# Token-first output products, fillers on TensorE and a re-ordered RWKV input in a float32 network of two blocks

**Trace summary.** How to read it: one execution, slowest core, us unless ns; L and a number is a source line. 1 busy time by engine, 2 the same in 40 slices (tenths; PEclk the granted TensorE clock), 3 DMA queues, 4 the chain that set the end, 5 groups by cost and what they waited for, 6 DMA issues and landing times.

```text
span 2189.1 us, 38908 instructions
## 1 busy us (share of the span) xinstructions
PE 2123.8 (97%) x13508; PEld 1805.0 (82%) x13508; DVE 1520.9 (69%) x2388; ACT 1152.3 (53%) x1986; POOL 352.7 (16%) x449
## 2 busy tenths in 40 slices
PE   8999999999999999999999999999999899899998
PEld 7888788888888788888887978887888678768886
DVE  6666966667667866666667757667766777777666
ACT  5445754545546655455455445456554544345445
POOL 1111111112111111122110001111211112301111
PEclk9999999999999999999999999999999999999999
DMA  6555435555555245556556545556555441115653
GB/s 249 201 184 182 131 127 201 183 190 177 188 196 185 98 155 201 189 167 200 183 191 231 174 154 192 191 184 234 185 182 198 147 137 50 61 68 193 199 184 121
DMA packets 104110, 375.53 MB, mean 172 GB/s; under 512 B 11696, under 2 KB 12208, under 8 KB 104016
## 3 DMA queue, kind: packets, MB, share of 16 engines
q1 hardware_dynamic: 104016, 374.24, 50.9%
HBM read 373.15 MB, written 1.05 MB: 171 GB/s over the span
## 4 chain that ended last, share of the span: by engine, by line
PE 86%; DVE 7%; ACT 4%; issue 1%; POOL 1%; DMA 1%; SPq 0%; DVEq 0%; ACTq 0%; POOLq 0%
PE bank L844 27%; PE bank L848 14%; PE bank L187 13%; PE bank L188 13%; PE bank L189 13%; DVE w_lo L181 2%; ACT act L463 1%; DVE act L568 1%; ACT work L425 1%; DVE x L553 1%; DMA work<-pt_dram 1%; PE bank L1114 1%; PE bank L2063 1%; ACT w_hi L174 1%; PE bank L2046 0%
## 5 line engine op out<-in xcount | busy, mean ns | idle before, releaser
L844 PE MATMUL bank<-act,w_hi 128*128 128x512 f32 x2816 | 708.3, 394 | 2.2 <-ACT w_hi L174 1.1
L844 PEld LDWEIGHTS bank<-act,w_hi 128*128 128x128 f32 x2816 | 518.0, 189 | 106.3 <-DVE act L568 3.3
L758 DVE TENSOR_TENSOR w_lo<-raw,w_hi 128x1024 fp32r<-128x1024 f32 x432 | 502.8, 1219 | 3.3
L749 ACT ACTIVATE w_hi<-raw 128x1024 fp32r<-128x1024 f32 x432 | 425.0, 1050 | 2.4
L848 PEld LDWEIGHTS bank<-act,w_lo 128*128 128x128 f32 x2816 | 384.8, 191 | 27.9
L848 PE MATMUL bank<-act,w_lo 128*128 128x256 f32 x2816 | 392.9, 282 | 0.0
L814 DVE TENSOR_TENSOR work<-bank,work 128x256 f32<-128x256 f32 x176 | 74.7, 424 | 386.4 <-ACT work L776 386.4
L181 DVE TENSOR_TENSOR w_lo<-raw,w_hi 128x1024 fp32r<-128x1024 f32 x248 | 294.6, 1219 | 64.3 <-ACT w_hi L174 64.2
L791 POOL TENSOR_TENSOR work<-work,rb 128x256 f32<-128x256 f32 x176 | 129.6, 737 | 1045.5 <-DVE work L811 1043.6
L187 PE MATMUL bank<-w_hi,g_hi 128*128 128x512 f32 x704 | 277.0, 393 | 0.9 <-DVE w_lo L181 0.3
L188 PE MATMUL bank<-w_lo,g_hi 128*128 128x512 f32 x704 | 275.9, 392 | 0.0
(11 more groups left out here) (278 smaller groups left out, 2219.6 us busy)
## 6 DMA issues: line engine op xcount, KB each, us to landing
raw<-w_dram SPq DMA_DIRECT2D x680, 512.0 KB, 4.4
work<-rows_dram SPq DMA_DIRECT2D x13, 512.0 KB, 6.0
work<-rrows_dram SPq DMA_DIRECT2D x5, 512.0 KB, 3.2
x<-x_dram SPq DMA_DIRECT2D x2, 512.0 KB, 4.0
out<-x SPq DMA_DIRECT2D x4, 256.0 KB, 2.1
work<-g_dram SPq DMA_DIRECT2D x1, 640.0 KB, 10.1
work<-dist_dram SPq DMA_DIRECT2D x2, 256.0 KB, 5.0
work<-ws_dram SPq DMA_DIRECT2D x1, 512.0 KB, 7.8
```

What stands on the lines that cost most here:

```text
L749: nc.scalar.activation(c.w_hi[:, n % RING, :], c.raw[:, n % RING, :], ACT.Copy).then_inc(c.hi_ready, 1)
L758: nc.vector.tensor_tensor(c.w_lo[:, n % RING, :], c.raw[:, n % RING, :], c.w_hi[:, n % RING, :].bitcast(F32), ALU.subtract).then_inc(c.lo_ ...
L844: nc.tensor.matmul(bank[:, :], c.w_hi[:, slot(m), k * P:(k + 1) * P], c.act[:, k, :, :], start=k == 0, stop=False)
```

**Old kernel.**

| | before |
|---|---|
| median of 3 runs | 2191.53 us (2188.96 to 2194.19) |
| profiled execution: its own time | 2190.98 us |
| its span in the trace | 2189.1 us |
| mean granted TensorE clock | 0.991 |
| TensorE busy | 2123.8 us, 97% |
| VectorE busy | 1520.9 us, 69% |
| ScalarE busy | 1152.3 us, 53% |
| GpSimd busy | 352.7 us, 16% |
| chain of waits that ended last | TensorE 86%, VectorE 7%, ScalarE 4% |

**Task.**

```python
# first block, twice (l = 0, 1)
x = x + 0.5 * swiglu_ffn(rms_norm(x, ffn1_norm[l]), ...)
x = x + concat([conv, pool, differential attention], -1) @ w_out[l]
x = x + 0.5 * swiglu_ffn(rms_norm(x, ffn2_norm[l]), ...)
x = rms_norm(x, post_norm[l])
# second block, twice (i = 0, 1; the mixer is a gMLP, then RWKV-7)
h = h + 0.5 * rms_norm_2(swiglu(rms_norm_2(h, g[0]), ffn_w13[i, 0], ffn_w2[i, 0]), g[1])
h = h + rms_norm_2(mixer(rms_norm_2(h, g[2])), g[3])
h = h + 0.5 * rms_norm_2(swiglu(rms_norm_2(h, g[4]), ffn_w13[i, 1], ffn_w2[i, 1]), g[5])
gate = jax.nn.sigmoid(rms_norm_2(h, g[6]) @ ple_w_gate[i])
h = h + rms_norm_2(gate * (p[i] @ ple_w_proj[i]), g[7])
```

**Modification.** Projections and the gated stage after the second feed-forward take the last four units' products for one token tile, then the other. The first token is squared, added and transposed during the second token's products, the last quarter is transposed inside the feed-forward, and `adds` goes by `ROWS` there and in the last output. `keep_busy` puts products whose results nobody reads ahead of waits of TensorE. In the RWKV input the mu products go from ScalarE to GpSimd, into the feed-forward before; two weight splits of VectorE go behind the mixed tiles; the gate's narrow products are taken by token and transposed later; the chunk decay is read from transposed tiles instead of sixteen two-column products. Cut to its core:

```diff
+def keep_busy(c, pe, count, bank, columns=S):
+    moving = c.half if columns == S else c.ident
+    for _ in range(count):
+        c.nc.tensor.matmul(bank[:, 0:columns], c.ident, moving, start=True, stop=True)
...
         c, s = self.c, self.s
-        t, h = self.QUADS[self.turned]
+        t, h = self.adds[self.turned]
...
     def tensor(self, pe):
-        while self.turned < 4:
+        if self.waiting:
+            keep_busy(self.c, pe, self.waiting, self.c.bank[4])
+        while self.turned < (3 if self.last_turn_inside() else 4):
             self.turn(pe)
+        if self.last_turn_inside():
+            keep_busy(self.c, pe, 1, self.c.bank[4])
+        if self.start:
+            keep_busy(self.c, pe, 4, self.c.bank[4], P)
         if self.plain is not None:
             self.spread_rows(pe)
...
         for t in range(NT):
+            if self.post is not None:
+                keep_busy(c, pe, 2, c.bank[3])
             pe.wait_ge(s["root"].sem, s["root"].at(t + 1))
             last = self.nc.tensor.transpose(c.bank[1][:, t * P:(t + 1) * P],
...
         k = self.made_high
         self.made_high += 1
         if k % 4 == 0:
-            act.wait_ge(s["turned"].sem, s["turned"].at(2 + k // 2))
+            act.wait_ge(s["turned"].sem, s["turned"].at(self.adds.index((1, k // 4)) + 1))
         if k >= 2:
...
         if self.units_first:
             self.units_hi(act)
+        if self.token_first:
+            for k in range(4):
+                self.high(act)
+            self.square(act)
+            self.high(act)
+            self.high(act)
         self.first_half_scalar(act)
...
             while self.made_high < KT:
                 self.high(act)
+        if self.plain is not None:
+            self.rows_out(act)
         if not self.units_first:
             self.units_hi(act)
...
-        elif self.spread and not self.rows_late:
+        elif self.spread and not self.rows_late and self.plain is None:
             self.rows_out(act)
...
+    def first_token_scalar(self, act):
+        while self.y_squared < 3:
+            self.square_y(act)
+        while self.squared < 2:
+            self.square(act)
+    def first_token_vector(self, dve):
+        while self.y_gained < 2:
+            dve.wait_ge(self.s["y_squares"].sem, self.s["y_squares"].at(self.y_gained + 1))
+            self.gain_y(dve)
+        self.mean_y(dve, 2)
+        if self.y_gained < 3:
+            self.gain_y(dve)
+        self.add_y(dve)
+        self.add_y(dve)
+    def second_token_vector(self, dve):
+        if self.y_gained < 4:
+            self.mean_y(dve, 3)
+            self.gain_y(dve)
+        self.add_y(dve)
+        self.add_y(dve)
...
             self.low(dve)
             for n in range(BEFORE):
                 c.split_lo(dve, n)
+        if self.token_first:
+            self.second_token_vector(dve)
...
+        if self.plain is not None:
+            return
...
     def __init__(self, c, by, sources, row, out):
-        self.order, self.early = self.QUADS, False
-        self.y_squared = self.y_gained = 0
+        self.order, self.adds, self.early, self.token_first = self.QUADS, self.ROWS, False, True
+        self.y_squared = self.y_gained = self.added = 0
         self.c, self.nc, self.by, self.sources, self.row, self.out = c, c.nc, by, sources, row, out
         self.post = None
         self.gain, self.gain_number = c.next_gain()
                                          ALU.pow).then_inc(s["y_root"].sem, 1)
     def vector(self, dve):
-        c, nc, s = self.c, self.nc, self.s
-        dve.wait_ge(s["gained"].sem, s["gained"].at(4))
-        for t, h in self.ROWS:
-            dve.wait_ge(s["y_root"].sem, s["y_root"].at(t + 1))
-            nc.vector.scalar_tensor_tensor(self.x(t, h), self.gained(t, h), self.y_root[:, t:t + 1],
-                                           self.x(t, h), ALU.mult, ALU.add).then_inc(s["x_new"].sem, 1)
+        self.second_token_vector(dve)
...
         with pool.Fori(0, LOOPS) as i:
             pool_step(pool, i, 2)
             pool_step(pool, i, 3)
+        if aside:
+            aside(pool)
         pool_step(pool, None, FT - 2)
         pool_step(pool, None, FT - 1)
...
         for half in (range(4), range(4, KT)):
             for k in half:
+                if k == 2 and join.turned < 4:
+                    join.turn(pe)
                 join.tile_there(pe, k)
                 by_high(0, gate[0], k)
                 by_high(1, up[0], k)
...
     def scalar(act):
         for m in range(count + BEFORE - AHEAD):
             c.split_hi(act, first + AHEAD + m)
-            if m == per and out.early:
-                out.first_half_scalar(act)
...
     def vector(dve):
         for m in range(count + BEFORE - AHEAD):
             c.split_lo(dve, first + AHEAD + m)
-            if m == per and out.early:
-                out.first_half_vector(dve)
+        out.first_token_vector(dve)
...
         for h in range(1 if by_token else 0, 2):
-            for k in range(per):
+            for k in range(per if h == 0 else per - 4):
                 product_a(c, pe, first + h * per + k, k, per, [c.bank[h], c.bank[2 + h]], tile0,
                           there if h == 0 else None, quad)
-                if h == 1 and k == 0 and out.early:
+        for t in range(NT):
+            for k in range(per - 4, per):
+                if (t, k) == (1, per - 1):
                     out.turn(pe)
                     out.turn(pe)
+                unit_there(c, pe, first + per + k)
+                last = product_t(c, first + per + k, k, per, [c.bank[1], c.bank[3]], t, tile0)
+                if t == 1:
+                    last.then_inc(c.unit_used, 1)
+            if t == 0:
+                last.then_inc(quad.sem, 1)
...
         score(pe, 3)
         attend(pe, 1)
         turn_probs(pe, 2)
+        pe.wait_ge(*at("biased", 2 * AH))
+        keep_busy(c, pe, 1, c.bank[head_bank[3]])
         attend(pe, 2)
+        keep_busy(c, pe, 2, c.bank[head_bank[3]])
         turn_out(pe, 0)
         turn_out(pe, 1)
...
         load(c.work[:, 6:8, :].rearrange("p a n -> p (a n)")[:, 0:1280], "g1")
         load(c.const[:, 384:1024], "rmask")
-    return Stage(sync)
+    def mix_weights(pool):
+        pool.wait_ge(c.lora_in.sem, c.lora_in.at(80))
+        for n in range(2):
+            part = slice(n * 64, (n + 1) * 64)
+            mus = c.cols[:, mu_col + (3 + n) * KT:mu_col + (4 + n) * KT]
+            last = c.nc.gpsimd.tensor_tensor(wa1_mu[:, :, part], wa1[:, :, part],
+                                             mus.unsqueeze(2).to_broadcast([P, KT, 64]), ALU.mult)
+        last.then_inc(c.mu_made.sem, 1)
+    return Stage(sync), mix_weights
...
     def tensor(pe):
         pe.wait_ge(c.lora_in.sem, c.lora_in.at(80))
+        keep_busy(c, pe, 2, c.bank[4])
         for i in range(KT):
             join.tile_there(pe, i)
             nc.tensor.matmul(c.bank[3][:, 0:S], wa1[:, i, :], hT[:, i, :], start=i == 0, stop=False)
-        pe.wait_ge(*at("mu_made", 1))
+        pe.wait_ge(c.mu_made.sem, c.mu_made.at(1))
...
                 pe.wait_ge(*at("low", KT + m // 2 - 3))
-            if m == 16:
-                pe.wait_ge(*at("decay", CHUNK_DECAY))
             if m in (16, 18):
                 pe.wait_ge(*at("low", KT + 2 + m // 2 - 7))
             bank = (K_BANKS, R_BANKS, K_BANKS)[i]
...
             if m == 3:
                 pe.wait_ge(*at("wide_out", 2))
                 pe.wait_ge(*at("mixed", MIX_G))
-                for j in range(KT):
-                    last = nc.tensor.matmul(c.bank[4][:, 0:S], g1[:, j, 0:P], xg[:, j, :], start=j == 0, stop=j == KT - 1)
-                last.then_inc(s["narrow"].sem, 1)
-                for j in range(KT):
-                    last = nc.tensor.matmul(c.bank[5][96:128, 0:S], g1[:, j, P:160], xg[:, j, :],
-                                            start=j == 0, stop=j == KT - 1)
+                for t in range(NT):
+                    for j in range(KT):
+                        last = nc.tensor.matmul(c.bank[4 + t][:, 0:160], xg[:, j, t * P:(t + 1) * P], g1[:, j, :],
+                                                start=j == 0, stop=j == KT - 1)
                 last.then_inc(s["narrow"].sem, 1)
             if m == 4:
-                pe.wait_ge(*at("narrow_act", 3))
+                pe.wait_ge(*at("narrow_act", G_ACT))
                 for q in range(4):
                     last = nc.tensor.matmul(c.bank[4 + q][:, :], incl, quad(sig, q), start=True, stop=True)
                 last.then_inc(s["cum"].sem, 1)
...
                 pe.wait_ge(*at("decay", W_EXC))
                 for p in range(PAIRS):
                     for t in range(NT):
-                        last = nc.tensor.matmul(c.bank[0][:, 4 * p + 2 * t:4 * p + 2 * t + 2],
-                                                sig[:, t, p * P:(p + 1) * P], incl[:, CHUNK - 1:P:CHUNK],
-                                                start=True, stop=True)
```

(136 more changed lines are left out.)

**Forecast.** TensorE, busy 97% of the span, was taken to bound the kernel. Joins 4, tail 1, clock 8 and RWKV input 3 us sum to 16 us off 2191.5, so 2175.5 us, range 2164 to 2187.

**Outcome.** The edit hardly moved the run time (-0.15%).

The changed kernel takes 2188.01 us (median of 21 runs, 2185.81 to 2192.72) beside 2192.37 us of the kernel before in the same session (median of 21, 2187.3 to 2195.2): a ratio of 0.9985, 95% interval 0.9979 to 0.9992. It is faster, by 4.4 us and not by 16, and lies above the range. The profiled execution took 2190.00 us, its span is 2188.2 us, and its mean granted clock is 0.996 (before 0.991).

A forecast was written before the change was run, and what follows sets the result against it.

The forecast's parts named there:

- The step that failed: Three joins like the project join: first token's work under second token's products, two adds left; 1.3 us each, 4 in all.
- The tail: End of the output: two of four adds go, the second root comes a little later; 1 us gained.
- The clock: Slices at a lower granted clock lose 15 us in all; fillers and whole transposes win back 8 us.
- the falls that were named: Three ten-microsecond slices at 0.83, 0.66, 0.68, and four more at two attentions, a post-norm join and the gated join.
- The RWKV input: RWKV input: two weight splits leave VectorE's path to the first mixed tiles, mu products leave ScalarE; 3 us gained.
- a wash: RWKV input: the gate's narrow products were counted as neither gain nor loss.
- that fall: RWKV input: the last clock fall, said to follow 4.86 us of two-column products, which whole transposes replace.
- The rival: Some 41 fillers on the path cost 27 us, less 5 of joins and tail: 2213 us; chance of slower 0.05.

**Why the prediction was wrong.**

The main cause of the outcome: taking the last four units token by token costs 7.0 us (the changed kernel takes 2188.01 us, with that order alone undone 2180.99 us), where the prediction let it gain 5. By itself, in the old kernel, it made the time 2200.85 us beside 2192.08. That miss of 12 us is about as large as the whole one (2188.01 us beside the predicted 2175.5), but only because the other misses, told below, nearly cancel, which is luck.

- **The step that failed.** The prediction said that the first token's squares, root and adds would run under the second token's products, that only two adds would stay behind the last product, and that this gives 1.3 us at each of three joins. They do run there, but they were not what ended the join. Behind the last product the second token's own chain remains: square, mean, root, add, transpose, split into high and low. From the last product to the feed-forward's first the time fell only from 5.19 to 4.61 us at the gMLP join and from 5.18 to 4.76 at the RWKV join. Adds were subtracted from a wait that the square and root still set.
- **What it left out.** The transposes had run in time in which TensorE stood still anyway; the prediction put their move at nothing. Put between products they cost 0.9 us per join. With the last group of them inside the feed-forward, its first 25 product records took 0.8 us more (4.97 to 5.78 us at both projections). With the transposes set back behind the last product, and three fillers fewer per join, these 25 records still took 5.40 us, so about half of the 0.8 us belongs to the order by token itself. That kernel took 2179.61 us; without that, the gain row issued early in both, 2185.33 us. Of these 5.7 us the traces show 2.9 at the joins. So much of what moved off a wait landed on the busy engine.
- **A late row became a stall.** At the RWKV projection's join the gain row, an input of the join's norm, is issued behind the unit loads; VectorE stood 5.30 us for it. In the kernel before, a wait of 5.00 us at the same place ended under the last products, where it cost nothing; the earlier adds met it. TensorE stood 2.34 us inside its products, and the granted clock of that 10-us window was 0.83. With the row issued earlier, alone, the kernel took 2185.33 us. In the traces 5.5 of the 7.0 us lie at this join, 4.2 of them by the late row.
- **The tail held.** The prediction took two of four adds off the end of the output: 8.34 us from the last product to the end became 7.32, the 1 us that was forecast.
- **The clock held in kind, less in size.** 8 us were forecast. All the falls that were named went, but the share of the fillers (products whose results nobody reads) is 4.9 us (2192.92 us without them), part of it mending falls that the token order makes: without fillers the windows at two of its joins had granted clocks of 0.70 and 0.71, where the kernel before had 0.84 and 1.00. In the traces with and without fillers the rest of the kernel differs by 8.0 us, and the RWKV recurrence takes 5.3 of them back (108.4 us with fillers, 103.1 without); whether the fillers do that is open.
- **The RWKV input was undersized.** 3 us were forecast beside its share of the clock; put back alone it cost 10.0 us (2197.97 us), two falls of the clock included. In the traces 2.8 us lie ahead of the first key product, 1.5 of them in eight products that ran in a window with a granted clock of 0.66 before and 1.00 after (5.24 to 3.72 us). Up to the second key half 3.9 us more went, 2.7 of them by the gate's narrow products, from 7.25 us (3.61 + 3.64) to 4.51, which the prediction called a wash. Around the two-column products and the fall of the clock 5.0 us went, 2.95 of them in these products themselves (4.86 us; the transposes in their place take 1.91). The prediction let that fall follow them; in the trace it began while they ran. The gate's later transposes took 1.2 us back, and a wait of 0.6 us for VectorE most of another 0.8.
- **The parts do not simply add up.** Undone one at a time, the parts are worth -4.9 - 10.0 + 7.0 = -7.9 us, and the whole gave -4.4. Added one after the other they do: the token order alone +8.8 us, the new input on top of it -7.9, the fillers on top of both -4.9, in sum -4.0. So the parts depend on each other: the input is worth 10.0 us beside fillers and 7.9 without, and the token order costs 8.8 us in the old kernel and 7.0 beside the other two.
- **Open.** The RWKV recurrence, whose code is the same, took 103.0 us in the profile before and 108.4 in that after (from the input's last product to the projection's first), with granted clocks of 0.98 and 0.95. Over eight profiled kernels, one execution each, it took 103.0 to 103.7 us in the three without fillers and 105.1 to 109.2 in the five with them. Its falls of the clock and waits such as one of 3.0 us differ from kernel to kernel; whether and why they come with the fillers was not tried.
- **The rival did not come.** The prediction's strongest way to the other side, 2213 us, needed every filler on TensorE's path and no clock back. At the RWKV join eight records of filler took 1.89 us behind the last product, and a wait of 0.67 us for the adds was still left behind them.

**What to carry to other kernels.**

Before work is taken ahead of a wait, follow the wait back to what ends it: adds beside a chain of square, root and add of the last tile saved 0.4 to 0.6 us per projection join here, and what the busy engine did while it waited (here the transposes, 0.9 us per join) has its price where it is put between products. When a consumer is moved earlier, look at every input that used to arrive just in time, above all at loads issued behind other loads. Fillers are worth their time only in waits that stay; work that has to be done anyway, such as transposes, goes there first. And parts of a change that are undone one at a time need not add up to the whole.

**What the runs showed of the hardware.**

- Products of two columns are far from free, and the clock fell with them each time. Sixteen of them (32 records) took 3.63 us at a granted clock of 1.00 in the two experiments with the old RWKV input, and right behind them it was 0.50. In the kernel before it fell to 0.50 while they ran: they took 4.86 us, and the products behind them 0.63 to 0.77 us instead of 0.39. Sixteen transposes of 128 columns in the same place took 1.91 us, and the clock stayed at 1.00.
- A row of 512 KB issued at 1946.77 us behind unit loads of the same size was waited for until 1953.94, 7.2 us; moved ahead of the last four loads it cost no wait. The Trainium skill (DMA: Bandwidth & Descriptors, "Two DMAs through the same engine are not ordered") says that within one queue of one DMA engine descriptors start in order; the late row agrees.
- The same instructions of the recurrence took between 103.0 and 109.2 us in eight profiles, a spread of 6.2 us, which is more than the whole measured gain of 4.4.
